# A layer pair on one core: the first modulation matrix taken by feature tile between two dense units, and an output norm placed earlier

**Profile.** One profiled execution on the slowest core, in us unless ns is written; L12 is line 12 of the kernel. 1 busy time (PEld: TensorE's weight loads), 2 busy tenths in 40 slices (PEclk: granted clock), 3 DMA queues, 4 the chain that ended last, 5 costly groups with the idle time before them and its releaser, 6 DMA issues.

```text
span 1469.1 us, 22792 instructions
## 1 busy us (share of the span) xinstructions
PE 1382.0 (94%) x9482; PEld 1140.0 (78%) x9482; DVE 648.8 (44%) x1160; ACT 560.2 (38%) x836; POOL 495.6 (34%) x139
## 2 busy tenths in 40 slices
PE   4899999888979999999997998999999999999998
PEld 1688866775878888888887777888788888888886
DVE  2644677453456433331018615688334544544002
ACT  2435455243342222231114434555355334334122
POOL 1243333014324434434332231112232434434434
PEclk9899999998989999999998999999999999999999
DMA  8662264101213232323311610101122232232311
GB/s 344 202 137 102 87 231 165 69 3 58 90 55 115 90 111 87 101 99 115 115 60 58 263 58 29 58 30 58 49 81 87 87 115 86 90 111 100 103 69 58
DMA packets 24741, 147.93 MB, mean 101 GB/s; under 512 B 2716, under 2 KB 3868, under 8 KB 9024
## 3 DMA queue, kind: packets, MB, share of 16 engines
q1 hardware_dynamic: 19296, 130.96, 25.3%
q10 hardware_dynamic: 5344, 15.51, 3.9%
HBM read 141.74 MB, written 4.72 MB: 100 GB/s over the span
## 4 chain that ended last, share of the span: by engine, by line
PE 83%; DVE 9%; ACT 3%; issue 2%; DMA 2%; POOL 2%; SPq 0%; ACTq 0%; DVEq 0%; POOLq 0%
PE bank L2009 23%; PE bank L2010 22%; PE bank L2011 22%; PE bank L2270 5%; PE bank L1161 2%; DMA raw<-in_weights 2%; POOL weight_lo L1272 2%; PE bank L2177 1%; PE bank L1152 1%; PE bank L1143 1%; DVE bank L1656 1%; ACT weight_hi L1317 1%; PE bank L1070 1%; DVE xres L1656 1%; DVE bank L1653 1%
## 5 line engine op out<-in xcount | busy, mean ns | idle before, releaser
L1272 POOL TENSOR_TENSOR weight_lo<-raw,weight_hi 128x2048 fp32r<-128x2048 f32 x98 | 445.4, 4545 | 824.7 <-ACT weight_hi L1317 824.6
L2009 PE MATMUL bank<-act_hi,weight_hi 128*128 128x512 f32 (+1 forms) x1136 | 435.1, 383 | 22.2 <-DVE act_lo L1653 7.1
L2011 PE MATMUL bank<-act_hi,weight_lo 128*128 128x512 f32 (+1 forms) x1136 | 426.1, 375 | 0.0
L2010 PE MATMUL bank<-act_lo,weight_hi 128*128 128x512 f32 (+1 forms) x1136 | 426.0, 375 | 0.0
L1317 ACT ACTIVATE weight_hi<-raw 128x2048 fp32r<-128x2048 f32 x98 | 185.2, 1891 | 394.1 <-PE bank L2011 384.0
L2009 PEld LDWEIGHTS bank<-act_hi,weight_hi 128*128 128x128 f32 x1136 | 217.4, 191 | 63.4 <-issue 15.6
L2011 PEld LDWEIGHTS bank<-act_hi,weight_lo 128*128 128x128 f32 x1136 | 217.0, 191 | 38.2
L2010 PEld LDWEIGHTS bank<-act_lo,weight_hi 128*128 128x128 f32 x1136 | 217.5, 191 | 34.9 <-issue 0.2
L2009 PE MATMUL bank<-weight_hi,hid_hi 128*128 128x512 f32 x352 | 136.9, 389 | 0.0
L2010 PE MATMUL bank<-weight_lo,hid_hi 128*128 128x512 f32 x352 | 136.9, 389 | 0.0
L2011 PE MATMUL bank<-weight_hi,hid_lo 128*128 128x512 f32 x352 | 136.9, 389 | 0.0
(11 more groups left out here) (361 smaller groups left out, 1715.3 us busy)
## 6 DMA issues: line engine op xcount, KB each, us to landing
raw<-in_weights SPq DMA_DIRECT2D x120, 1024.0 KB, 4.8
w<-in_w ACTq DMA_DIRECT2D x2, 2048.0 KB, 10.4
bias_rows<-grow ACTq DMA_DIRECT2D x1, 2560.0 KB
xres<-in_x SPq DMA_DIRECT2D x4, 512.0 KB, 7.1
strip<-bias_rows ACTq DMA_DIRECT2D x1, 2048.0 KB, 9.2
out<-xres SPq DMA_DIRECT2D x3, 512.0 KB, 2.6
row_a<-in_ln_g ACTq DMA_DIRECT2D x2, 512.0 KB, 4.0
row_b<-in_ln_b ACTq DMA_DIRECT2D x2, 512.0 KB, 4.8
```

The source lines that it names most:

```text
L1272: pool.tensor_tensor(wlo[i % SPLIT][:, :size], raw[n % RAW][:, :size], whi[i % SPLIT][:, :size], ALU.subtract).then_inc(lo_ready, 1)
L2009: pe.matmul(o, l[0], r[0], start=first, stop=False)
L2010: pe.matmul(o, l[0], r[1], start=False, stop=False)
L2011: return pe.matmul(o, l[1], r[0], start=False, stop=last)
```

**Starting point.**

| what | value |
|---|---|
| median of 3 runs | 1465.18 us (1463.45, 1465.18, 1474.99) |
| the profiled execution | 1470.98 us |
| its span, first to last instruction | 1469.1 us |
| mean granted TensorE clock | 0.975 of full |
| PE busy | 1382.0 us (94%) |
| DVE / ACT / POOL busy | 648.8 / 560.2 / 495.6 us |

**Reference program.**

```python
x = layer_norm(x, emb_ln_g, emb_ln_b)
mod = silu(c) @ w_ada + b_ada                 # c: [1, 1024], w_ada: [1024, 6144]
sh1, sc1, gt1, sh2, sc2, gt2 = split(mod, 6)
h = x * (1.0 + sc1) + sh1
p = h @ w_in                                  # u, v of a gated unit; r, k, v and lora columns
y_a = gmlp_spatial_gating(p[:, :1024], ...)
y_b = rwkv7_time_mix(p[:, 1024:], ...)        # 8 heads of 64; a recurrence over tokens
                                              # y normed per head, then (y*g + b + bonus) * gate
mix = concat(y_a, y_b) @ w_out
x = layer_norm(ALPHA * x + gt1 * mix, ...)
...                                           # a gated FFN, then a second block
```

**Patch.**

1. **Units.** `ada0_k` becomes all 1024 rows of `w_ada` by 128 columns of `sh1` and the 128 matching ones of `sc1`. Its product (`ada_block`) is complete when this one unit has landed. It sums in four rows, which a product with a column of ones at rows 0, 32, 64 and 96 (`columns_block`) adds up and turns to features at once. Unit `k0` is fetched after `ada0_1`, before `ada0_2`; lora1 and k1 follow the eighth.
2. **The opening's order.** For each tile: `ada_block`, ACT's copy (`mod_half`), `columns_block`, DVE's `mod_column`, ACT's `affine_hi`, DVE's `affine_lo`. PE puts the products of lora0 (from tile 0) and k0 (two tiles behind) between them. The dense order becomes lora0, k0, lora1, k1. The split of k0 stands in ACT's list between `affine_hi(0)` and `affine_hi(1)`.
3. **First norm.** Statistics, root, reciprocal and normalising go token tile by token tile; two tiles of `x` are fetched ahead of lora0.
4. **DMAs.** The fifteen constants go from ACT's queue to SP's, behind ada0_7, k1 and r0.
5. **Output norm of pairs 0 and 1.** `AT_END` moves from the stages m to g1 to the stages q4 to m2.

```diff
-    win = [("lora0", ((lora, 256),)), ("lora1", ((lora + 160, 128),))]
-    win += [(f"k{j}", ((base + MIX + 256 * j, 256),)) for j in range(2)]
+    win = [("lora0", ((lora, 256),)), ("k0", ((base + MIX, 256),)), ("lora1", ((lora + 160, 128),)),
+           ("k1", ((base + MIX + 256, 256),))]
...
+    first = [(f"ada0_{k}", "w_ada", 0, KC, ((k * P, P), (DM + k * P, P))) for k in range(KC)]
...
-    units = win[:1] + [(f"ada0_{k}", "w_ada", k * P, 1, ((0, 2 * DM),)) for k in range(KC)] + win[1:] + ada
+    units = win[:1] + first[:2] + win[1:2] + first[2:] + win[2:] + ada
...
-AT_END = {("m", 0): [("norm", 0, 0), ("norm", 1, 0)], ("m", 1): [("norm", 0, 1), ("norm", 0, 2)],
-          ("m2", 0): [("norm", 1, 1), ("norm", 1, 2), ("norm", 0, 3), ("norm", 0, 4)],
-          ("m2", 1): [("norm", 1, 3), ("norm", 1, 4), ("norm", 0, 5)], ("z4", 0): [("norm", 0, 6), ("norm", 1, 5)],
-          ("z4", 1): [("norm", 1, 6), ("norm", 0, 7)], ("g1", 0): [("norm", 1, 7)]}
+AT_END = {("q4", 1): [("norm", 0, 0), ("norm", 1, 0)], ("r2", 0): [("norm", 0, 1), ("norm", 0, 2)],
+          ("r2", 1): [("norm", 1, 1), ("norm", 1, 2)], ("tb", 1): [("norm", 0, 3), ("norm", 0, 4)],
+          ("r3", 0): [("norm", 1, 3), ("norm", 1, 4), ("norm", 0, 5)], ("m", 0): [("norm", 0, 6), ("norm", 1, 5)],
+          ("m", 1): [("norm", 1, 6), ("norm", 0, 7)], ("m2", 0): [("norm", 1, 7)]}
...
+        root_of_variance(0, 0)
+        root_of_variance(1, 1)
+        convert()
+        normalise(0, 0, S["xn_ready"])
...
+        normalise(0, 3, S["xn_ready"])
+        mod_half(1)
+        affine_hi(0)
+        convert()
+        affine_hi(1)
+        for k in range(2, KC):
+            mod_half(k)
+            affine_hi(k)
...
+        def mod_column(k):
+
+            b, sh, sc = bank(("cols0", k)), pc[:, COLS["b_sh1"] + k:COLS["b_sh1"] + k + 1], modc[:, k:k + 1]
+            await_full(dve, ("cols0", k))
+            ts(affine[:, 0, k:k + 1], b[:, 257:258], sc, col("emb_g", k), ALU.add, ALU.mult)
+            ts(affine[:, 1, k:k + 1], b[:, 257:258], sc, col("emb_b", k), ALU.add, ALU.mult)
+            stt(affine[:, 1, k:k + 1], b[:, 256:257], sh, affine[:, 1, k:k + 1], ALU.add, ALU.add, sem=drain(("cols0", k), "dve"))
...
+        def ada_block(b):
+
+            n = UNIT_AT[f"ada0_{b}"]
+            claim(pe, ("ada0", b))
+            raw_ready(pe, n)
+            for k in range(KC):
+                r = slice(ROW * (k % 4), ROW * (k % 4) + ROW)
+                mm = pe.matmul(bank(("ada0", b))[r, 0:256], col("c", k).to_broadcast([P, ROW]),
+                               raw[n % RAW][:, 256 * k:256 * k + 256], start=k < 4, stop=k >= 4)
+            mm.then_inc(ada_used, 1)
...
-        for i in range(5):
-            ada(i)
+        pe.wait_ge(S["consts_ready"], 4)
+        ada_block(0)
+        columns_block(0)
+        ada_block(1)
         pe.wait_ge(load["consts"], 32)
-        turn_x("h1", (S["xn_ready"], 0), features=range(KC - 1))
-        for i in range(5, KC):
-            ada(i)
-        columns(0)
-        turn_x("h1", (S["xn_ready"], 0), features=range(KC - 1, KC))
...
+        turn_x((0, 1), wait=True)
+        columns_block(1)
+        lora0 = next_unit("lora0")
+        first_products("lora0", lora0, 0)
+        for b in range(2, KC):
+            ada_block(b)
+            if b > 2:
+                first_products("lora0", lora0, b - 2)
+            turn_x((b,))
+            columns_block(b)
+            if b == 4:
+                k0 = next_unit("k0")
+            if b >= 4:
+                first_products("k0", k0, b - 4)
+        first_products("lora0", lora0, KC - 2)
+        first_products("k0", k0, KC - 4)
+        first_products("lora0", lora0, KC - 1)
+        for k in range(KC - 3, KC):
+            first_products("k0", k0, k)
```

More of the change, by code:

```diff
@@ L139 @@
 HALF = SEQ // 2
+W_IN1 = ("lora0", "k0", "lora1", "k1", "r0", "r1", "v0", "v1", "pv0", "pv1", "pu0", "pu1")
 class Order:
@@ L1190, in build @@
     block = ctx.enter_context(nc.Block())
-    W_IN1 = ("lora0", "lora1", "k0", "k1", "r0", "r1", "v0", "v1", "pv0", "pv1", "pu0", "pu1")
     CHUNK_TILES = ((0, 1), (2, 3))
@@ L1208, in _ @@
         sp.dma_start(pc[:], src["params"]).then_inc(load["params"], 16)
+        for t in range(2):
+            sp.dma_start(xres[:, t, :], src["x"][0, tok(t), :]).then_inc(load[f"x{t}"], 16)
         for n in range(len(UNITS)):
@@ L1218, in _ @@
             if n == 0:
-                for t in range(TT):
+                for t in range(2, TT):
                     sp.dma_start(xres[:, t, :], src["x"][0, tok(t), :]).then_inc(load[f"x{t}"], 16)
@@ L1330, in normalise @@
             a.done(act.activation(xres[:, t, :], xres[:, t, :], ACT.Identity, bias=mv[:, t, 0:1], scale=rstd[:, t:t + 1]), sem)
-        for t in range(TT):
-            normalise(0, t, S["xn_ready"])
         def ada_rows_act(n):
@@ L1338, in ada_rows_act @@
             a.done(act.activation(ada_rows[n], bank(("ada", n))[:], ACT.Copy), drain(("ada", n), "act"))
-        ada_rows_act(0)
-        def affine_hi(stage, part):
-            if isinstance(part, str):
-                for k in range(KC):
-                    await_full(act, (stage, k))
-                    a.done(act.activation(act_hi[:, k, :], bank((stage, k))[:], ACT.Copy, scale=col(part, k)),
-                           drain((stage, k), "act"))
-                return
-            act.wait_ge(S["affine1"], part // 2 + 1)
-            for k in range(KC):
-                await_full(act, (stage, k))
-                a.done(act.activation(act_hi[:, k, :], bank((stage, k))[:], ACT.Identity,
-                                      bias=affine[:, part + 1, k:k + 1], scale=affine[:, part, k:k + 1]),
-                       drain((stage, k), "act"))
@@ L1424, in _ @@
         for name in W_IN1:
-            if name != W_IN1[-1]:
+            if name not in ("lora1", "k1", W_IN1[-1]):
                 convert()
@@ L1705, in _ @@
             d.step(V.memset(eps[:, n:n + 1], value))
+        d.step(V.memset(group_rows, 0.0))
+        for n in range(4):
+            d.step(V.memset(scalars[ROW * n:ROW * n + 1, 0:1], 1.0), S["consts_ready"])
         d.step(V.memset(restart[:], 1.0))
@@ L2034, in product @@
                              step == 0, step == KC - 1)
-            if stage is not None:
-                for j in range(blocks):
-                    claim(pe, (name, j))
-                for k in range(KC):
-                    pe.wait_ge(S["h_lo"], k + 1)
-                    for j in range(blocks):
-                        mm = product(j, k)
-                        if k == KC - 1:
-                            mm.then_inc(full_sem((name, j))[0], 1)
-                return
             for j in range(blocks):
@@ L2187, in columns, with turn_x @@
             mm.then_inc(filled[job(("cols", n))[0]], 1)
-        def turn_x(stage, ready, source=xres, features=range(KC), tiles=range(TT)):
+        def turn_x(features, wait=False):
             for k in features:
-                claim(pe, (stage, k))
-            for n, t in enumerate(tiles):
-                pe.wait_ge(ready[0], ready[1] + n + 1)
+                claim(pe, ("h1", k))
+            for t in range(TT):
+                if wait:
+                    pe.wait_ge(S["xn_ready"], t + 1)
@@ L2195, in turn_x, with first_products @@
                 for k in features:
-                    mm = pe.transpose(bank((stage, k))[:, tok(t)], source[:, t, P * k:P * k + P], ident[:])
-                    if n == TT - 1:
-                        mm.then_inc(filled[job((stage, k))[0]], 1)
+                    mm = pe.transpose(bank(("h1", k))[:, tok(t)], xres[:, t, P * k:P * k + P], ident[:])
+                    if t == TT - 1:
+                        fill(("h1", k), mm)
+        def first_products(name, weights, k):
+            (hi, lo), w = weights
+            if k == 0:
+                for j in range(2):
+                    claim(pe, (name, j))
+            pe.wait_ge(S["h_lo"], k + 1)
+            for j in range(2):
+                c = slice(P * j, P * j + P)
+                mm = three(bank((name, j))[:], (hi[:, k, c], lo[:, k, c]), (act_hi[:, k, :], act_lo[:, k, :]), k == 0, k == KC - 1)
+                if k == KC - 1:
+                    mm.then_inc(full_sem((name, j))[0], 1)
@@ L2235, in _ @@
             else:
-                dense_feature(name, 1 if name == "lora1" else 2, stage="h1" if name == W_IN1[0] else None)
-            if name == "lora0":
-                pe.wait_ge(load["rel"], 32)
-                claim(pe, "bias")
-                fill("bias", pe.matmul(bank("bias")[0:N_HEADS, :], relb[0:N_BUCKETS, :], onehot[0:N_BUCKETS, :],
-                                       start=True, stop=True))
+                dense_feature(name, 1 if name == "lora1" else 2)
             if name == "r0":
```

150 lines of the change are left out of this document (84 added, 66 removed).

**Predicted.** PE bounds the kernel (83% of the span), so time is won only where it waits or runs at lower clock: opening -10, output norm -5, against median 1465.18 gives 1450 us; own range 1445 to 1455, with rivals 1442 to 1463.

**Outcome.** Run time went down by 0.76%.

Nine runs of the changed kernel have a median of 1457.98 us, nine of the kernel before beside them 1468.59 us: ratio 0.9924, 95% interval 0.9907 to 0.9941, so 11.2 us faster (8.7 to 13.7). Forecast were 15. The profiled execution took 1455.25 us (span 1453.4, mean granted clock 0.983), 15.7 less than that of before; why this pair differs by more than the medians is told with the last experiment.

What follows compares the result with a forecast made beforehand.

Steps and rivals of the forecast that it cites:

- the 0.45: Chance given to a measured time within 1% of the kernel before; over 1% faster had 0.48, slower 0.07.
- Rivals 2 and 4: Lower clock through all of lora0 and k0, 1480 us, chance 0.07; new norm waits in q4 to m2, 1454, 0.07.
- rival 1: Opening: lower clock lasts until the last modulation block, r0 at about 84 us; 1457 us, chance 0.11.
- First product: Opening: PE's first dense product at 22.6 us instead of 43.41, with the second modulation block at 16.70 us.
- Rival 3: Opening: POOL's split of k0 holds DVE's two-input subtraction for tile 1, up to 3 us lost; 1453 us, chance 0.07.
- The clock: Opening: PE at the lower clock costs 2 us, between 0 and 2.7; sign: granted clock 1.00 from 28 us on.
- The landing: Opening: modulation unit 4, fetched after POOL's split of k0, lands at 32.9 us; PE wants it at 31.2; costs 1.7 us.
- 37.1: Forecast from first product to end of k0: 33.4 us of PE work, 1.7 for one landing, 2 for the clock.
- The norm: Second half: output norm's DVE work moves under solid PE, removing PE waits and half-clock time; -5 us, bounds -6 and 0.
- The 1 us of new wait: Second half: additions after r2 and r3 stand behind norm work on DVE; 0 to 2 us of new wait, 1 taken.
- Moved DMAs: Opening: fifteen constants moved from ACT to SP, behind fetches needed 10 us and more later; counted as nothing.
- 256-column products: Opening: modulation block as eight products of 256 columns instead of four of 512; counted as nothing, at most 5 us.

Runs made afterwards that it cites:

- e4: Changed kernel with PE's second modulation block ahead of the first column products; ratio to the kernel before 0.9910.
- e5: Changed kernel with both edits: offset by a one-tensor-input operation, second modulation block ahead of the first column products; ratio to the kernel before 0.9906.
- e3: Changed kernel with the first norm's offset computed by an operation with one tensor input and the root as scalar operand; ratio to the kernel before 0.9916.
- e10: The last experiment: the changed kernel measured once more, unedited; ratio to the kernel before 0.9926, profile span 1459.2 us.
- e1: Changed kernel with the output norm of pairs 0 and 1 back in stages m to g1, so the new opening alone; ratio to the kernel before 0.9963.
- e8: Changed kernel with the first norm's tile-wise order undone on DVE, statistics of all tiles first; one run, first product 12.43 us after the first block.
- e6: Changed kernel with free offset and second block first, plus 14 never-read PE products ahead of the first modulation block; ratio to the kernel before 0.9913.

**Why the prediction was right, and where it was not.**

- **Direction, path and range** held: faster, both parts gain, 1457.98 us within 1442 to 1463. The size did not: 11.2 us of 15, and 1457.98 lies outside the forecast's own 1445 to 1455. Of that 3.4 us are the kernel before, whose median is 1468.59 in nine runs and was 1465.18 in three. The gain is 0.76%, so that of the chances the 0.45 for a change within 1% came. Rivals 2 and 4 did not: half pace lasted 5.4 us from the first product and not 28, and no wait of PE for DVE is left in q4 to m2.
- **The number of rival 1 is luck.** It says 1457 (1458, if half of the time from 22.6 to 46 us is taken as 11.7 us and not 10), but its mechanism was not there: the clock rose at 31.87 us, not behind the last modulation block, and r0 came at 81.53 us, not at 84.
- **The failed step is "First product", 22.6 us; 26.50 were measured.** It took the second block at 16.70 us because its unit lands as before, and that is where e4 puts it (2.36 us after the first). But on PE's list the columns stand ahead of it, and they depend on ACT's list (two normalisations ahead of the copy) and DVE's. The normalising did end about as forecast (20.35 us); the transposes, forecast to end at 20.0, ended at 24.05 behind the late block. The prediction had POOL's split of lora0 running to 15.5 us, a time into which the tile-wise offsets fall, and did not set the two beside each other. By e5, which removes the order and the hold, the two make 2.4 of the 3.9 us. The rest is mainly work of PE at half pace: 1.01 us of column products ahead of the transposes, which the step did not count, and 1.97 us for the transposes instead of 1.3.
- **Rival 3 had the right mechanism at the wrong place.** POOL did hold DVE at k0's split as described (2.68 us at 29.00), and it cost nothing there, as PE came to that tile only at 33.42 us. It cost 2.3 us at lora0's split (e3), where one number per row was held for 3.31 us. The Trainium skill (SBUF — State Buffer, Who interferes with whom) has the rule for two inputs in memory, and says that with at most one, outside the modes that use both ports, there is no conflict; the rows agree with both halves, 3.31 us in the changed kernel and 0.21 in e3.
- **The clock** cost about what was taken: half pace from 26.5 to 31.9 us is 2.7 us, 2 were taken. Its mark, 1.00 from 28 us on, was missed: the record of the rise stands at 31.87.
- **The landing** cost 0.21 instead of 1.7 us. PE was ready for unit 4 at 35.88 us instead of 31.2, 4.7 later, and the landing moved by only 3.2 (36.09 instead of 32.9), as k0's split stands behind the first `act_hi`. With the same opening e10 and e1 paid 1.01 and 1.59 us.
- **That 37.2 us from the first product to the end of k0 agree with 37.1** is in part luck: 2.7 for the clock instead of 2, 0.21 for the landing instead of 1.7, and so 0.9 more work than the 33.4.
- **The norm** gave 5.4 to 5.7 us, 5 forecast. The 1 us of new wait behind DVE's additions after r2 and r3 did not come. What is left up to g1 is 0.59 us for ACT's copy of z, a kind of wait that the kernel before had too (0.47 and 0.34 us).
- **Moved DMAs, 256-column products**: taken as nothing. No wait of PE for the moved constants shows, and a block takes 1.07 us at full pace, as before (1.06).
- **The sum**: 6.1 + 5.5 = 11.7 us on the path in the profiles (from unrounded marks), against 15; the term that was mis-sized most is the first product, by 3.9 us.

**What to carry to other kernels.**

When work is moved earlier, draw for each engine what stands ahead of it on its own list and on the lists of whoever feeds it: a block whose data has landed can wait 3.3 us behind a copy that it does not need. Look for tiny VectorE operations with two inputs in memory under a long GpSimd instruction, and give one of them as a scalar operand. Compare two profiled executions by marks on the path before comparing their ends, as a stretch at half clock that falls on one of them is as large as the effect sought.

**What was not expected of the hardware.**

- A VectorE operation of one element per row was held 3.31, 3.28 and 1.58 us until GpSimd's 4.5 us split ended (the change, e4, e8), and takes 0.16 us free. How long it takes was set by what was left of the other engine's instruction, not by its own size.
- The view's granted clock does not show the slow stretch at the start: in e6 the added passes start 0.86 us apart until 8.6 us and 0.43 after, in the changed kernel dense products 0.43 and then 0.23 us apart, at 1.00 throughout. The lists of clock records begin only with the rise (8.99 and 31.87 us); what stands ahead of the first record is to be read from the distance of starts. The Trainium skill (TensorE: Matmul & The Clock Gate, Part 1, Seeing it yourself) warns that on trn2 such clock events have been seen to be unreliable; here the records that there are fit the pace, and what misleads is the time without any.
- In one and the same kernel 19 us under a fully busy PE ran at 1.00 in one profile and at 0.64 in another, which is 5.8 us of span.
